# Expert rows stored by GpSimd, later sums, and the low half of a small activation pair on GpSimd

**Profile.** The page is one execution under the profiler, slowest core; times in us unless marked ns, Lnnn a source line. Parts: engine busy times, 40 slices in busy tenths (PEclk is TensorE's granted clock), DMA queues, the critical chain, the costliest instruction groups (busy, mean ns, idle before and its releaser), DMA issues.

```text
span 1340.8 us, 17898 instructions
## 1 busy us (share of the span) xinstructions
PE 1291.3 (96%) x6630; PEld 1068.6 (80%) x6630; DVE 1106.8 (83%) x1029; ACT 963.9 (72%) x946; POOL 57.2 (4%) x74
## 2 busy tenths in 40 slices
PE   9999999999999999999899999999999999999696
PEld 9988888889987788777677788877778877778584
DVE  5647655566586999999999988999998899998597
ACT  6645544444675777899898877799877789978474
POOL 1200000000001120000000000000000000002000
PEclk9999999999999999999999999999999999999798
DMA  9925555544317999999999999999999999999950
GB/s 363 391 75 212 210 187 187 187 170 158 123 43 297 419 410 420 405 422 421 398 422 420 405 422 421 395 421 422 404 421 422 421 396 422 422 421 421 418 223 33
DMA packets 65184, 444.17 MB, mean 331 GB/s; under 512 B 7817, under 2 KB 8225, under 8 KB 13649
## 3 DMA queue, kind: packets, MB, share of 16 engines
q1 hardware_dynamic: 60336, 425.99, 78.9%
q0 software_dynamic: 4624, 17.03, 3.4%
q10 hardware_dynamic: 144, 0.07, 0.0%
HBM read 430.46 MB, written 12.59 MB: 330 GB/s over the span
## 4 chain that ended last, share of the span: by engine, by line
PE 63%; DVE 18%; issue 9%; DMA 6%; ACT 3%; POOL 0%; SPq 0%; DVEq 0%; ACTq 0%; POOLq 0%
PE ps L596 15%; PE ps L598 14%; PE ps L597 14%; DVE wlo L1612 13%; PE ps L660 6%; PE ps L661 3%; PE ps L1179 3%; DMA raw<-w_moe 2%; PE ps L1174 2%; DMA y_rows<-work 2%; PE ps L1138 2%; DMA work<-y_rows,mx 1%; PE ps L1059 1%; ACT raw L1275 1%; ACT whi L1219 1%
## 5 line engine op out<-in xcount | busy, mean ns | idle before, releaser
L1612 DVE TENSOR_TENSOR wlo<-raw,whi 128x2048 fp32r<-128x2048 f32 x395 | 892.9, 2286 | 120.9 <-ACT whi L1219 119.3
L1219 ACT ACTIVATE whi<-raw 128x2048 fp32r<-128x2048 f32 x228 | 436.6, 1916 | 146.4 <-PE ps L598 141.5
L1548 ACT ACTIVATE whi<-raw 128x2048 fp32r<-128x2048 f32 x168 | 314.3, 1911 | 21.7 <-PE ps L1174 15.6
L596 PE MATMUL ps<-whi,xt 128*128 128x512 f32 (+1 forms) x616 | 244.5, 397 | 17.4 <-DVE wlo L1612 13.1
L598 PE MATMUL ps<-whi,xt 128*128 128x512 f32 (+1 forms) x616 | 239.8, 389 | 0.0
L597 PE MATMUL ps<-wlo,xt 128*128 128x512 f32 (+1 forms) x616 | 239.5, 389 | 0.0
L596 PEld LDWEIGHTS ps<-whi,xt 128*128 128x128 f32 x616 | 116.4, 189 | 45.6 <-DVE wlo L1612 15.9
L598 PEld LDWEIGHTS ps<-whi,xt 128*128 128x128 f32 x616 | 116.4, 189 | 24.4
L597 PEld LDWEIGHTS ps<-wlo,xt 128*128 128x128 f32 x616 | 116.6, 189 | 22.2
L1179 PE MATMUL ps<-wlo,xt 128*128 128x512 f32 x448 | 124.3, 399 | 6.3 <-DVE wlo L1612 3.9
L660 PE MATMUL ps<-xt,whi 128*128 128x512 f32 x352 | 124.3, 398 | 0.0
(11 more groups left out here) (308 smaller groups left out, 1426.3 us busy)
## 6 DMA issues: line engine op xcount, KB each, us to landing
raw<-w_moe SPq DMA_DIRECT2D x336, 1024.0 KB, 23.9
raw<-w_dense SPq DMA_DIRECT2D x61, 1024.0 KB, 4.9
x_slots<-hth POOLq DMA_DIRECT2D x16, 256.0 KB, 13.6
raw<-vec_rows POOLq DMA_DIRECT2D x4, 1024.0 KB, 7.4
y_rows<-work SPq DMA_DIRECT2D x8, 512.0 KB, 22.8
raw<-w_dense SPq DMA_DIRECT2D x4, 512.0 KB, 7.2
biasb<-x_slots POOLq DMA_DIRECT2D x12, 128.0 KB, 7.7
x<-x_in SPq DMA_DIRECT2D x2, 512.0 KB, 5.7
```

The lines of the kernel that those rows point to most:

```text
L596: mm(o, lh, rh, start=start, stop=False)
L1219: A(unit(whi, j), raw[:, slot * UNIT:(slot + 1) * UNIT], ACT.Copy).then_inc(hi_rdy, 1)
L1548: A(unit(whi, j), raw[:, s * UNIT:(s + 1) * UNIT], ACT.Copy).then_inc(hi_rdy, 1)
L1612: dve.tensor_tensor(unit(wlo, j), raw[:, slot * UNIT:(slot + 1) * UNIT], unit(whi, j).bitcast(F32), ALU.subtract).then_inc(lo_rdy, 1)
```

**Old kernel.**

| what | value |
|---|---|
| median of three runs | 1341.18 us (1341.01 to 1342.81) |
| profiled execution, its own time and span | 1342.93 us, 1340.8 us |
| TensorE busy, VectorE busy, ScalarE busy, GpSimd busy (of the span) | 1291.3, 1106.8, 963.9, 57.2 us |
| unit loads, issue to landing, 554 to 660 us (expert 2): least, median, most | 13.4, 18.2, 23.8 us |
| the same, 1195 to 1230 us (expert 7) | 25.6, 26.5, 30.0 us |
| stores to `y_rows`, issue to landing, median of 8 | 22.8 us |
| GpSimd's loads of 128 KB from `x_slots`, issue to landing | 5.4, 6.4, 7.2 us |
| the low part of a pair on VectorE (L2155), 128x256 | 0.42 us, 28 times |
| VectorE's wait there for ScalarE, at the last block of an expert | 1.9 us in four |
| the one subtraction on GpSimd (L512), 128x512 | 1.27 us |

**Task.**

```python
# per expert e: the tokens routed to it, D = 1024, D_FF_EXPERT = 3584
y = jnp.dot(jax.nn.silu(jnp.dot(xb, w_gate[e])) * jnp.dot(xb, w_up[e]), w_down[e])
y_rows = y_rows * row_w[:, None]                       # the gate of each (token, expert) pair
out = jax.ops.segment_sum(y_rows, row_tok, num_segments=n_tok)
x = layer_norm(ALPHA * x + out, o_ln2_g, o_ln2_b)
```

**Modification.** The store to `y_rows` leaves the sync engine's program and is issued by GpSimd as soon as the rows are there, after it has issued the row loads of the expert that follows. In the small experts the low part of the activation pair is computed by GpSimd and not by VectorE; the product before it stays. The first three of the eight sums are placed at units 18, 20 and 22 and not at 15, 18 and 21.

```diff
--- before.py
+++ after.py
@@ -127,7 +127,7 @@
 ROWS_TURN = PER_EXP - 10
 TURN_AT = PER_EXP - 6
 ROUTE_AT = (1, 2, 4, 5, 7, 8, 10, 13, 14, 16, 19, 22, 25)
-PICK_AT = (15, 18, 21, 24, 27, 29, 32, 35)
+PICK_AT = (18, 20, 22, 24, 27, 29, 32, 35)
 
 
 
@@ -465,18 +465,12 @@
                     sp.wait_ge(lo_rdy, N_DENSE + m - 2 * DENSE_SLOTS + 1)
                 load(w_moe[m], moe_slot(m)[0])
             for m in range(SLOTS, PER_EXP):
-                if m == SLOTS + 4:
-                    sp.wait_ge(ye_rdy, 1)
-                    sp.dma_start(y_rows[0:P, :], y).then_inc(y_out, 16)
                 sp.wait_ge(lo_rdy, N_DENSE + m - SLOTS + 1)
                 load(w_moe[m], moe_slot(m)[0])
             sp.wait_ge(order_rdy, 1)
             with sp.Fori(1, N_EXP) as e:
                 which = sp.value_load(order[0:1, bass.ds(e, 1)], min_val=0, max_val=N_EXP - 1)
                 for j in range(PER_EXP):
-                    if j == SLOTS + 4:
-                        sp.wait_ge(ye_rdy, e * 2 + 1)
-                        sp.dma_start(y_rows[bass.ds(e * P, P), :], y).then_inc(y_out, 16)
                     sp.wait_ge(lo_rdy, e * PER_EXP + (N_DENSE + j - SLOTS + 1))
                     load(w_moe[which * PER_EXP + j], moe_slot(j)[0])
 
@@ -541,6 +535,18 @@
                 pool.indirect_dma_start(out=xg, out_offset=None, in_=x_rows[:, :],
                                         in_offset=bass.IndirectOffsetOnAxis(ap=slot_tok[:, 0:1], axis=0),
                                         bounds_check=TOK - 1, oob_is_err=False).then_inc(ga_in, 16)
+
+            def small_hidden_lo(e):
+
+                for c in range(EC):
+                    pool.wait_ge(m_hi, e * EC + (c + 1))
+                    high, low = hidden_pair(c)
+                    pool.tensor_tensor(low, htmp[:, 0:4 * CAP].rearrange("p (k n) -> p k n", k=4), high.bitcast(F32),
+                                       ALU.subtract).then_inc(m_lo, 1)
+
+            def store_y(n):
+                pool.wait_ge(ye_rdy, 2 * n + 1)
+                pool.dma_start(y_rows[n * P:(n + 1) * P, :], y).then_inc(y_out, 16)
 
             pool.wait_ge(s_max, 8 * len(GROUPS))
             pool.memset(y, 0.0).then_inc(ye_rdy, 1)
@@ -567,6 +573,10 @@
                     else:
                         pool.dma_start(xg[32 * q:32 * q + 32, :],
                                        x_slots[n * P + 32 * q:n * P + 32 * q + 32, :]).then_inc(ga_in, 16)
+                store_y(n - 1)
+                if n - 1 in SMALL:
+                    small_hidden_lo(n - 1)
+            store_y(N_EXP - 1)
             pool.wait_ge(flag_rdy, 1)
             pool.wait_ge(y_out, 16 * N_EXP)
             pool.wait_ge(ga_ps, N_EXP)
@@ -2149,20 +2159,11 @@
                     dve.tensor_tensor(htmp[:, 0:4 * CAP], htmp[:, 0:4 * CAP], ps[4][:, 4 * CAP:8 * CAP],
                                       ALU.mult).then_inc(s_mul, 1)
 
-                def hidden_pair_lo(c):
-                    dve.wait_ge(m_hi, e * EC + (c + 1))
-                    high, low = hidden_pair(c)
-                    dve.tensor_tensor(low, htmp[:, 0:4 * CAP].rearrange("p (k n) -> p k n", k=4), high.bitcast(F32),
-                                      ALU.subtract).then_inc(m_lo, 1)
-
                 for j, (what, c, half) in enumerate(EXP_ORDER):
                     if (what, half) == ("gate", 0) and c:
                         product(c - 1)
-                    if (what, half) == ("gate", 1) and c:
-                        hidden_pair_lo(c - 1)
                     if j == PER_EXP - 4:
                         product(EC - 1)
-                        hidden_pair_lo(EC - 1)
                     if j == PER_EXP - 1:
                         for nn in range(2):
                             dve.wait_ge(s_low, k * 2 + nn + 1)
```

**Effect.** The kernel now needs 1.1% more time.

| | us |
|---|---|
| before, median of 4 | 1341.1 (1341.01 to 1342.81) |
| after, median of 4 | 1355.9 (1355.38 to 1358.39) |
| ratio, 95% interval | 1.0111 [1.0093, 1.0129] |
| profiled execution after, its own time and span | 1355.38, 1353.6 |

What follows compares the result with a forecast made beforehand. VectorE was taken to bound the small experts and TensorE a large one, with the DMA engines full and unit loads queuing. 1341.2 - 12 (wait) - 3.5 (low part) gave about 1326 us, range 1319 to 1331.

Steps and rivals of the forecast that it cites:

- is wanted two units later: Small experts: GpSimd's slower subtraction, an estimated 0.65 us for 256 columns, is needed only two units later; no cost in the sum.
- The saving that became a cost: Small experts: moving the low part frees VectorE of 11 us, most expected lost, so minus 3 to 4 us.
- The wait in the last expert: VectorE's 12.12 us standstill at the first sum goes, with the store on GpSimd's queue: minus 12 us.
- The strongest way to the other side: GpSimd's 28 subtractions and stores delay VectorE or first down products 0.7 us each, 20 us, near 1346; same 0.03, slower 0.03.
- The loads as pacemaker: Small experts: unit loads set the pace, 14 slots at 2.5 us, landing time at most about 30.5 us against 26.5.
- the landing time of 18.2 us: Unit loads in expert 2 were said to land 18.2 us after issue, against 26.5 us early in expert 7.

**Why the prediction was wrong.**

**The main cause.** The change was forecast to take about 15 us off and added 14.8 (1341.1 to 1355.9 us), because GpSimd's subtraction of the low part is kept out by VectorE's own subtractions, at the least until the one that runs has ended. In the first of the seven blocks of a small expert it took 7.1 to 7.3 us for about 0.6 us of work: VectorE went through three of its instructions of 2.28 us, and GpSimd ended 0.6 us after the last. The down products need its result, so TensorE stood still for 5.2 us in each small expert; ScalarE waited for GpSimd too, and VectorE, without rounded weights from ScalarE, stood still for 4.8 us. Made to wait for GpSimd at these places, VectorE let the first subtraction through in 0.7 to 1.1 us, and the kernel took 1338.8 us, 17 us less. With the low part put back on VectorE altogether it took 1328.4 us. By the traces of the change, experts 1 to 6 lost 27.0 us and the rest of the kernel won 14.2.

The Trainium skill, page "SBUF — State Buffer", section "SBUF: two separate sides", says that VectorE with two SBUF operands and GpSimd share one pair of ports, held as a lock for a whole instruction. The trace agrees, with GpSimd ending 0.58 to 0.59 us after a VectorE subtraction and the next of VectorE taking 2.82 and not 2.28 us; but in the first block of each small expert GpSimd waited through three instructions and not only through the one that ran when it came, as it did in the other blocks.

**The step that failed: that GpSimd's slower subtraction, estimated at 0.65 us, costs nothing because it "is wanted two units later".** The 0.65 us was right for GpSimd alone: an added subtraction of the same size took 0.63 us with no VectorE instruction beside it. Taken as its length beside a VectorE without gaps it was wrong: 0.9 to 7.3 us. Two units are about 4.6 us at 2.3 us each, less than the first one took. The estimate came from a single GpSimd subtraction at 7 us of the span, far ahead of the experts, and the row that made VectorE the bound, a timeline with no idle time in it, was also the warning that another user of its operands would find no gap.

**The saving that became a cost.** The low part was to free VectorE of 0.33 us seven times in a small expert, 11 us in all with the waits at the ends, of which 3 to 4 us were counted. In expert 6 one block of six units, from one product on VectorE to the next, took 13.88 us before (1106.98 to 1120.86) and 14.10 us after (1161.33 to 1175.43): VectorE saves 0.33 us and pays about 0.55 us for the GpSimd instruction in its way. So even a block without a stall lost 0.22 us. The first block of expert 6 took 19.60 us (1127.54 to 1147.14), 5.7 us more than before, and those of the other three 5.4, 6.1 and 5.4 us more. Together the first blocks make 22.6 of the 27.0 us by which expert 6 ended late.

**The wait in the last expert.** It was put at 12 us, and with the stores and sums changed and the low part left on VectorE the kernel took 13.0 us less (1341.4 to 1328.4): the store in a queue of its own took the wait away, as forecast, while the later place of the sums wasn't needed, as the rows had landed some 14 us before the time at which VectorE had come to the old one (1226.6 and 1240.5 us). One part of the price was left out: after the wait TensorE's granted clock was 0.50 from 1256 to 1260 us, the lower level of 1.2 GHz, and its next 14 matmuls started some 0.43 us apart and not 0.23, an estimated 3 us on top of the 11.5 us for which it stood still. And it isn't a fixed credit. With the low part alone moved, and the old stores and sums, the last expert and the norm behind it took 130.8 us, as with the new ones (130.5 and 130.9; 145.1 before). The stalls in the small experts let the loads drain from 26.8 to 7.4 us between issue and landing, and the old store behind them then landed in time. So the store half won nothing on top of the low half: 1356.1 us without it, 1355.9 with it.

**The strongest way to the other side** was named by its place: GpSimd's 28 subtractions and its stores hold up VectorE or the first down products, at 0.7 us each, 20 us, with 0.06 put on anything but faster. The price was 27.0 us and not 20, and it did not come evenly, but mostly as one stall of over 5 us in each of four experts. And the stalls themselves took away the wait in the last expert, worth 14 us, which the forecast had put down to the stores alone.

**The loads as pacemaker.** That most of VectorE's saved 11 us would be lost to the queue of loads was not tested: no run here made VectorE faster in the small experts. One reading behind it was wrong: the landing time of 18.2 us, given to expert 2, was that of expert 1 (554 to 660 us); the loads of expert 2 (660 to 767 us) landed in a median of 26.7 us.

**What to carry to other kernels.**

Before work goes from VectorE to GpSimd, look at whether VectorE's row has gaps where the work would run: here, in a row without gaps, the moved subtraction waited, and then took 0.54 us out of VectorE where 0.33 us had been saved. Where work must be moved, a wait on VectorE at that spot can be cheaper than none. And a wait that hangs on a backlog of transfers can go away by itself when something ahead of it becomes slower, so the gains of two halves of a change should be measured one by one and together.

**What the hardware showed that was not expected.**

The lock-out is not one instruction long: GpSimd came 0.01 to 0.13 us after a VectorE subtraction had started and waited for the end of that one and of two more, in all four small experts; in other blocks it got in at the end of the one that ran (0.9 to 2.6 us in all). The moment of arrival goes with it without exception: in the changed kernel, with the low part alone moved and with one subtraction added, all eleven long waits began at most 0.13 us after the start of a VectorE subtraction, and every GpSimd subtraction that came 0.21 us or more after the start of one that still ran got in at its end. Why so, these runs don't settle. Nor do they show how long such a wait can get: the long ones ended when VectorE ran out of work, since ScalarE, which feeds it, was waiting for GpSimd.

The same 1 MB loads on the same queue landed 26.8 us after issue or 7.4 us after it in the last small expert, with the same number of slots, according to which side was ahead.

The Trainium skill, page "GPSIMD Engine Reference", section "Instruction dispatch", gives about 6 us for the first call of a freshly loaded GpSimd kernel. That would have fitted the 7.2 us, but an added subtraction just after a DMA issue took 0.63 us here, and the one behind it still 7.2 to 7.3 us in three small experts.
